# Expert weights in 16 KB rows, each half issued when the half before it in its place has been read

## The edit

All pieces but the last three (which still come in 2, 2 and 4 parts) now come in at least two parts: pieces 10 to 92 are loaded as two halves of 2 MB with rows of 16 KB, and each half is issued when the same half of the piece in its place is read. `fills` gives 1 for the last three and 2 for all others but piece 5. TensorE's program has the same instructions; only the count that it waits for changes with `fill_of`, and it still waits for the whole piece.

```diff
         def fills(n):
 
-            return 4 if n == RING else 2 if n < 2 * RING else 1
+            return 4 if n == RING else 1 if n in TAIL_PARTS else 2
...
                     reader = (p, n - RING) if n >= RING else (p - 1, max(range(n, PIECES, RING)))
-                    if n < 2 * RING:
+                    if n not in TAIL_PARTS:
                         for i in range(fills(n)):
                             sp.wait_ge(sm["pieces_read"], quarters_read(*reader, 4 * (i + 1) // fills(n)))
                             load_part(n, i, fills(n))
                     else:
                         sp.wait_ge(sm["pieces_read"], quarters_read(*reader))
-                        if n in TAIL_PARTS:
-                            load_tail(n)
-                        else:
-                            load(n, 0, PIECE, ring_full[slot_of(n)])
+                        load_tail(n)
```

## The program it belongs to

```
logits = xt @ w_router + b_router            # 32 experts, top 4 per token
hgu  = xt[tok] @ w_gate_up[e] + b_gate_up[e] # w_gate_up[e]: 1024 x 2048
gate = min(hgu[:, 0::2], 7); up = clip(hgu[:, 1::2], -7, 7)
act  = gate * sigmoid(1.702 * gate) * (up + 1)
y    = act @ w_down[e] + b_down[e]           # w_down[e]: 1024 x 1024
out  = sum over a token's 4 experts of softmax gate * y
```

## Baseline

| | |
|---|---|
| median of three runs | 1249.24 us (1248.1 to 1250.7) |
| profiled execution: its own time | 1249.68 us |
| profiled execution: span from first to last instruction | 1247.9 us |
| TensorE (PE) busy | 1194.9 us, 96% of the span |
| VectorE, ScalarE busy | 294.0 us, 187.6 us |
| HBM read | 445.61 MB (MB of a million bytes) |
| mean granted clock of TensorE | 0.990 |

### Profiler output for the unedited kernel

The page is one execution under the profiler, slowest core; times in us unless marked ns, Lnnn a source line. Parts: engine busy times, 40 slices in busy tenths (PEclk is TensorE's granted clock), DMA queues, the critical chain, the costliest instruction groups (busy, mean ns, idle before and its releaser), DMA issues.

```text
span 1247.9 us, 16206 instructions
## 1 busy us (share of the span) xinstructions
PE 1194.9 (96%) x7242; PEld 574.9 (46%) x7242; DVE 294.0 (24%) x644; ACT 187.6 (15%) x358; POOL 7.8 (1%) x18
## 2 busy tenths in 40 slices
PE   7999999999999999999998999999998999898987
PEld 5788678875533333434333333334333433333332
DVE  2166454433321111211111111111211111111111
ACT  3354212224110100000010000000000000010002
POOL 0000000000000000000000000000000000000000
PEclk9999999999999999999999999999999999999999
DMA  8432645339999999999999999999999999999994
GB/s 297 126 129 79 210 176 169 114 142 388 372 406 414 425 432 431 430 431 434 427 433 432 429 431 430 429 433 431 428 434 428 431 435 428 429 432 431 430 424 176
DMA packets 34748, 448.83 MB, mean 360 GB/s; under 512 B 11328, under 2 KB 11600, under 8 KB 18416
## 3 DMA queue, kind: packets, MB, share of 16 engines
q1 hardware_dynamic: 24336, 440.36, 84.1%
q0 software_dynamic: 1296, 4.34, 1.1%
q10 hardware_dynamic: 9040, 3.01, 1.0%
HBM read 445.61 MB, written 2.10 MB: 359 GB/s over the span
## 4 chain that ended last, share of the span: by engine, by line
PE 73%; DMA 26%; DVE 1%; issue 0%; ACT 0%; DVEq 0%; ACTq 0%
PE ps L1611 27%; DMA ring<-w_gate_up 25%; PE ps L1225 8%; PE ps L1636 8%; PE ps L1315 7%; PE ps L1596 5%; PE ps L1665 3%; PE ps L1498 2%; PE ps L1302 2%; PE ps L1619 2%; PE ps L1655 1%; PE ps L1646 1%; PE ps L1255 1%; PE ps L1560 1%; DMA consts<-cst 1%; PE ps L1274 0%
## 5 line engine op out<-in xcount | busy, mean ns | idle before, releaser
L1611 PE MATMUL ps<-ring,xacc 128*64 128x512 f32 x2048 | 469.3, 606 | 24.5 <-DMA ring<-w_gate_up 23.0
L1611 PEld LDWEIGHTS ps<-ring,xacc 128*64 128x64 f32 x2048 | 143.9, 138 | 315.5 <-issue 309.2
L1636 PE MATMUL ps<-ring,aT 128*64 128x512 f32 x992 | 218.7, 593 | 8.9 <-DMA ring<-w_down 8.9
L1636 PEld LDWEIGHTS ps<-ring,aT 128*64 128x64 f32 x992 | 73.6, 137 | 149.8 <-issue 149.8
L1177 DVE TENSOR_SCALAR gc<-ps 128x512 f32<-128x512 f32 x32 | 22.1, 692 | 394.1 <-PE ps L1611 394.1
L1133 DVE TENSOR_TENSOR xacc<-ps,consts 128x512 f32<-128x512 f32 x32 | 22.1, 692 | 343.7 <-PE ps L1596 343.7
L1225 PE MATMUL ps<-hT,wbuf 128*128 128x256 f32 (+1 forms) x432 | 99.2, 387 | 0.8 <-DVE hT L827 0.8
L1225 PEld LDWEIGHTS ps<-hT,wbuf 128*128 128x128 f32 (+1 forms) x432 | 81.5, 191 | 16.5 <-issue 3.1
L1315 PE MATMUL ps<-hT,wbuf 128*128 128x256 f32 x384 | 85.6, 381 | 0.0
L1315 PEld LDWEIGHTS ps<-hT,wbuf 128*128 128x128 f32 x384 | 72.1, 190 | 11.4 <-issue 1.8
L786 ACT ACTIVATE sgm<-gc 128x512 f32<-128x512 f32 x32 | 20.2, 630 | 372.0 <-DVE gc L1177 372.0
(11 more groups left out here) (246 smaller groups left out, 664.6 us busy)
## 6 DMA issues: line engine op xcount, KB each, us to landing
ring<-w_gate_up SPq DMA_DIRECT2D x55, 4096.0 KB, 36.0
ring<-w_down SPq DMA_DIRECT2D x28, 4096.0 KB, 34.3
ring<-w_gate_up SPq DMA_DIRECT2D x16, 2048.0 KB, 11.1
wbuf<-w_in SPq DMA_DIRECT2D x25, 512.0 KB, 3.3
wbuf<-w_in SPq DMA_DIRECT2D x12, 1024.0 KB, 5.0
ring<-w_down SPq DMA_DIRECT2D x6, 2048.0 KB, 11.9
wbuf<-w_in SPq DMA_DIRECT2D x2, 2048.0 KB, 8.1
wbuf<-w_out SPq DMA_DIRECT2D x8, 512.0 KB, 4.9
```

Source lines behind the costliest of these rows:

```text
L1611: last = mm(bank(GU_BANK + q, 0, 512, slice(64 * half, 64 * half + 64)), x_, w[:, :, half, :], start=k == 0, stop=k == KT - 1, skip_group_ ...
L1636: last = mm(bank(b, 0, 512, slice(64 * half, 64 * half + 64)), turned[:, c0:c0 + SLOTS], w[:, D * r + 512 * half:D * r + 512 * (half + 1)] ...
```

## Forecast, written ahead of the run

The prediction took the stream of weights to bound the kernel, ending with piece 92's landing plus TensorE's tail. Shorter rows +5.6 and the closed gap -1.5 gave +4.1 us on 1249.24, so 1253.3 us, range 1248.8 to 1256.3.

## Measured

The kernel needs nearly the same time, 0.41% more.

The changed kernel takes 1254.94 us (median of six runs, 1254.08 to 1255.57); the kernel before, on the same chips, 1250.45 us (six runs, 1248.1 to 1252.08). The ratio is 1.0041 with a 95% interval of 1.0031 to 1.0051: slower by 0.41%, 3.9 to 6.4 us. The forecast was +4.1 us.

What follows compares the result with a forecast made beforehand.

Steps and rivals of the forecast that it cites:

- The bound: From about 610 us the stream of weights sets the pace; the end is piece 92's landing plus a 46 us tail.
- The cost of the rows: Pieces 10 to 92: 16 KB rows instead of 32 KB cost 0.067 us a piece, 5.6 us in all (1.8 to 8.8).
- The gap: Around 386 us the DMA queue runs empty; issuing piece 10's first half early gains 1.5 us (0.8 to 1.8).
- SP at nothing: On SP, 83 more DMA issues and 83 more waits cost 0, covered by its waiting for TensorE's reading.
- TensorE's program at nothing: On TensorE, the same instructions and whole-piece waits; waits grow only by the stream's loss, from 32 to about 36 us.
- The clock behind the last wait: After TensorE's last wait the granted clock drops to 0.62 for 4.4 us; left in at 0, bound -1.6 us.
- The sum: Whole kernel: +5.6 - 1.5 = +4.1 us on 1249.24, giving 1253.3 us; chance 0.71.
- What was to be seen: In the changed profile: 428 to 429 GB/s, six pieces in 58.7 us, no dip at 384 us, last release about 1205.5.
- The rival that the row costs little: In the weight stream, 16 KB rows run at 430 GB/s: cost 1.8 less gap 1.5, +0.3 us, 1249.5 us; chance 0.21.
- The rival that late issue is what TensorE waits for: At TensorE's 19 waits, earlier issue could remove up to 31.9 us, 1217 us; chance 0.06 together with a small faster outcome.
- The rival of a start for each DMA: In the DMA queue, each of 83 added DMAs costs 1.5 us, 125 us in all, 1374 us; chance 0.02.

## Looking back

### Why the prediction was right

**The bound.** Right: TensorE waits, the stream sets the end, and piece 92 is the last release. The run with 1.56% fewer bytes shows it, and the chain after has the same shape.

**The cost of the rows.** Right in place and sign, a little small in size, and near by some luck. The step put 0.067 us on a piece, 5.6 us in all; the halves issued late measured 6.24 us, and the stretches say 4.194 / 427.4 - 4.194 / 431.0 = 0.082 us, 6.8 in all. The short stretches of the earlier trace rows gave 428.7 GB/s, the long ones of the new kernel 427.4; 11 to 20 us are too short for a rate that is wanted to 0.3% (374 to 385 us holds halves in both kernels, and read 429 before and 427 after). The step set this rate against another measure, the spacing of waits, and of that it took two cycles, 58.30 and 58.39 us, where the nine cycles of the kernel before have a mean of 58.6, since some are longer (59.8 us from the release at 1025.05 to that at 1084.87). Both terms of its difference were too small, 9.784 us a piece where the nine cycles of the changed kernel give 9.86, and 9.717 where those of the kernel before give 9.77, and the errors largely cancelled. Set against 9.77, the step would have come to 0.8 us; by stretches on both sides, to its own 4.3. It left open whether row or DMA is charged; it is the row.

**The gap.** Right in place and sign: 1.5 was put down, 1.40 measured on its own and 1.25 as the difference of two kernels' profiles. With 0.8 us of scatter between single profiles the size is shown only roughly; the medians say 0.6 to 3.4.

**SP at nothing, TensorE's program at nothing.** Right: twice the DMAs with unchanged rows cost +0.03 us, and with the 83 added waits, in the changed kernel, the DMA share stayed at 1.01 and TensorE's waits grew from 31.9 to 35.1 us, where some 36 were forecast.

**The clock behind the last wait.** Left at 0 with a bound of -1.6. It fell in the changed kernel's profile as in that of before (6.85 and 7.07 us for the 24 matmuls), so it dropped out of that comparison. In the profiles with only piece 10 in halves and with the halves late it stayed up (5.37), in the latter behind a wait of 2.81 us, the same as in the changed kernel. What decides it is not shown; it moves a single execution by a third of the effect.

**The sum.** +4.1 forecast, 4.99 by SP's row, 4.5 in the medians; the 0.9 us by which the first is higher are mostly the rows' term. Of the 1.6 us between the 1253.3 us of the forecast and 1254.94, 1.2 are that the kernel before itself took 1250.45 in these runs and not 1249.24. What was to be seen: six pieces in 58.7 us were forecast, 59.1 came, but this sign was weak, since the nine cycles of the kernel before had 58.6 and not 58.3; a release at 1205.5 us, 1206.93 came. The rival that the row costs little (+0.3 us) fell by the result, 3.9 to 6.4 us. The rival that late issue is what TensorE waits for fell by the changed kernel's waits, which grew, and by the halves issued late, which took as long as those issued early. The rival of a start for each DMA fell by the two DMAs with long rows.

The Trainium skill's 3 cycles for a packet (DMA: Bandwidth & Descriptors, "Why small descriptors are slow (HBM only)") would, by the prediction's estimate, have made 2.3 us of what measured 6.2 to 6.8. The runs agree that a row has a fixed cost, but here it is some 10 ns and not 3.5. The Trainium skill's fixed 2 us of a DMA (SBUF — State Buffer, "The DMA setup-cost knee") did not show in a full queue here: 83 DMAs more cost +0.03 us.

### What to carry to other kernels

In this kernel, where a stream of transfers fills its engines, issuing earlier was worth only the gap that it closed, and each extra row was paid in full: find the gap, split the one transfer at it, and leave the others long. Splitting a transfer helped beyond that where the reader waits for the parts, at the end, where the reader's tail begins. A rate that decides by less than 1% is read from stretches of 100 us or from the spacing of one waiter's releases over many cycles, not from 10 us or from two cycles, and the same measure is taken on both sides.

### What the runs showed of the hardware that was not expected

The 16 DMA engines do not finish a piece together. The time from the landing of a piece's first engine to its last was 0.83 us for piece 10 of the kernel before, and 6.9 us for piece 92; TensorE waits for the last. The 16 landings of piece 92, worked out from the trace's records, in us:

```
1194.58 1194.67 1194.95 1195.06 1195.06 1195.46 1195.53 1196.83
1199.46 1199.72 1201.01 1201.14 1201.14 1201.32 1201.43 1201.44
```

Piece 10 came just behind the gap; from there the spread grew in steps: 0.8, 1.9, 2.0, 3.6, 3.5, 5.1, 5.1 and 6.7 us at pieces 10, 20 and so on to 80. The landing that comes first keeps an even pace all along (9.712 us a piece); others lost some 6 us on the way. That they are the same engines throughout is not in the trace, whose landings carry no engine's number.

The records also have 34 packets of 16 KB on the queue that the page calls `instruction`, from 410 to 1243 us, one about every 25 us and about 1.07 us long. Of some 10,400 packets of the ring in that time 33 took about 1.7 us instead of 1.2, and 30 of these stand within 2 us of one of the 34. By an estimate the 30 packets of the instruction queue ahead of piece 92's landing, 1.07 us each, and the half microsecond of the longer packets are some 48 us together; the 16 landings fell behind the first by 51 us in total between piece 10 and piece 92. That the fetching of instructions makes these engines late is argued from this; no run changed the fetches. The spread is much the same whatever the rows are (second half of piece 93: 6.8 us in the kernel before, 7.3 in the changed one, 7.3 with quarters, 6.2 with two DMAs), so it explains nothing of the difference between them.

On the engine that lands first the cost of a row can be read with little else in it. From the first landing of piece 10 to the first of piece 92 (with parts, of the first part), a piece took there, in us, and a row more on an engine cost against the line named:

```
32 KB rows, before                  9.712
16 KB rows, changed kernel          9.788   8 rows more than before:   9.6 ns each
16 KB rows, halves issued late      9.785   8 rows more than before:   9.2 ns each
8 KB rows, quarters                 9.940  24 rows more than before:   9.5 ns each
32 KB rows, two DMAs                9.714   no row more, one DMA more:  2 ns in all
one row of 32,256 bytes             9.562
two rows of 16,128 bytes            9.637   8 rows more than one row:  9.4 ns each
```

Four pairs give 9.2 to 9.6 ns, and 83 x 0.076 = 6.3 us is close to what the release by piece 92 moved without the gap (6.24). That they agree so closely is partly luck: the two other kernels with rows of 32 KB, read from the second half of piece 10 to pieces 92 and 91, give 9.720 and 9.718 us, 0.006 to 0.008 above the kernel before, which is 1 ns on a row. So a row costs some 9 to 10 ns, and a DMA more in a full queue is free to within some 10 ns. The 9.717 us that the prediction took from two cycles of the kernel before is nearly the pace of this first engine (9.712), while the latest landing, which TensorE waits for, took 9.785 us a piece from piece 10 to piece 92.
